# Banded attention with its bias and sink added by TensorE in PSUM, and shorter lags between the engines

### Which function is being tuned?

```python
def banded_sink_attention(q, k, v, sinks, rel_bias):
    ...
    s = jnp.einsum('bnqhgd,bnkhd->bnhgqk', qb, k_band) * (HEAD_DIM ** -0.5)
    dist = qi[:, None] + BLOCK - kj[None, :]
    in_window = (dist >= 0) & (dist < WINDOW)
    bias = rel_bias[t5_causal_bucket(dist)]
    s = jnp.where(mask, s + bias, NEG_INF)
    m = jnp.maximum(jnp.max(s, axis=-1, keepdims=True), sink)
    p = jnp.exp(s - m)
    probs = p / (jnp.sum(p, axis=-1, keepdims=True) + jnp.exp(sink - m))
    o = jnp.einsum('bnhgqk,bnkhd->bnqhgd', probs, v_band)
...
h = h + attn @ w_o
h = h + swiglu_ffn(rmsnorm(h, norm_ffn), w_up, w_down)   # then the final rmsnorm
```

### What was edited?

Each unit's bias tile gets a 193rd column that holds the sink. TensorE first writes bias and sink into the score's PSUM bank (identity times the bias tile) and then adds the score onto its first 192 columns. VectorE takes the row maximum from PSUM over 193 columns, and ScalarE takes the exponential from PSUM over 193 columns, whose row sum holds the sink's share. The separate bias addition, sink minimum, sink exponential and sink sum are gone. The query copies are four on VectorE and four on ScalarE. Two bias products stand ahead of the first score; transposes follow a score by two steps instead of four, and value products by three instead of five.

```diff
-        bias, _ = place("bias", [P, BAND_UNITS, MID], F32)
+        bias, _ = place("bias", [P, BAND_UNITS, MID + 1], F32)
...
-        b_p = tmp[:, :, 0:MID]
+        b_p = tmp[:, :, 0:MID + 1]
...
+        def band_q_places(kv, part):
+            src = turned_part(kv // 2)[64 * part:64 * part + 64, 2 * (kv % 2):2 * (kv % 2) + 2, :]
+            return src, bq[64 * (kv % 2):64 * (kv % 2) + 64, kv // 2, part:GROUP:2, :]
...
-            pe.wait_ge(turn_read, 2)
-            for s in range(BAND_UNITS + 5):
+            def band_bias(s):
+                u = BAND_U0 + s
+                if s == 0:
+                    pe.wait_ge(bias_masked, 2)
+                if s >= 3:
+                    pe.wait_ge(probs, u - 2)
+                mm(ps[:, S_BANK[u % 3], 0:MID + 1], ident, bias[:, s, :], start=True, stop=False, skip_group_check=True)
+            def band_scores(s):
+                u = BAND_U0 + s
+                kv, pair = s // 2, s % 2
+                p0 = 64 * (kv % 2)
+                if kv == 0:
+                    pe.wait_ge(turn_read, 1)
+                elif kv == 2:
+                    pe.wait_ge(turn_read, 2)
+                mm(ps[:, S_BANK[u % 3], 0:MID],
+                   bq[p0:p0 + 64, kv // 2, 2 * pair:2 * pair + 2, :].rearrange("p g q -> p (g q)"),
+                   bk[p0:p0 + 64, kv // 2, :], start=False, stop=True, skip_group_check=True).then_inc(scores, 1)
+            def band_turns(v):
+                u = BAND_U0 + v
+                pe.wait_ge(band_scaled, v + 1)
+                pe.wait_ge(turned_copied, u - 1)
+                for b in range(2):
+                    ins = nc.tensor.transpose(ps[0:B_ROWS, PT_BANK[u % 2], b * P:(b + 1) * P],
+                                              b_p[:, u % 4, b * B_ROWS:(b + 1) * B_ROWS], ident)
+                ins.then_inc(probs_turned, 1)
+            def band_values(v):
+                u = BAND_U0 + v
+                kv = v // 2
+                pe.wait_ge(turned_copied, u + 1)
+                for e in range(2):
+                    for b in range(2):
+                        c = b * P + e * OWN
+                        ins = mm(ps[64 * e:64 * e + 64, O_BANK[v // 4], v * OWN:(v + 1) * OWN],
+                                 bv[0:B_ROWS, b, kv * B_D:(kv + 1) * B_D], b_pt[0:B_ROWS, u % 2, c:c + OWN],
+                                 start=b == 0, stop=b == 1, skip_group_check=True)
+                ins.then_inc(pv_done, 1)
+            band_bias(0)
+            band_bias(1)
+            for s in range(BAND_UNITS + 3):
                 if s < BAND_UNITS:
-                    u = BAND_U0 + s
-                    kv, pair = s // 2, s % 2
-                    p0 = 64 * (kv % 2)
-                    pe.wait_ge(max_ready, u - 2)
-                    mm(ps[:, S_BANK[u % 3], 0:MID],
-                       bq[p0:p0 + 64, kv // 2, 2 * pair:2 * pair + 2, :].rearrange("p g q -> p (g q)"),
-                       bk[p0:p0 + 64, kv // 2, :], start=True, stop=True).then_inc(scores, 1)
-                v = s - 4
-                if 0 <= v < BAND_UNITS:
-                    u = BAND_U0 + v
-                    pe.wait_ge(band_scaled, v + 1)
-                    pe.wait_ge(turned_copied, u - 1)
-                    for b in range(2):
-                        ins = nc.tensor.transpose(ps[0:B_ROWS, PT_BANK[u % 2], b * P:(b + 1) * P],
-                                                  b_p[:, u % 4, b * B_ROWS:(b + 1) * B_ROWS], ident)
-                    ins.then_inc(probs_turned, 1)
-                v = s - 5
-                if 0 <= v < BAND_UNITS:
-                    u = BAND_U0 + v
-                    kv = v // 2
-                    pe.wait_ge(turned_copied, u + 1)
-                    for e in range(2):
-                        for b in range(2):
-                            c = b * P + e * OWN
-                            ins = mm(ps[64 * e:64 * e + 64, O_BANK[v // 4], v * OWN:(v + 1) * OWN],
-                                     bv[0:B_ROWS, b, kv * B_D:(kv + 1) * B_D], b_pt[0:B_ROWS, u % 2, c:c + OWN],
-                                     start=b == 0, stop=b == 1, skip_group_check=True)
-                    ins.then_inc(pv_done, 1)
+                    band_scores(s)
+                if s + 2 < BAND_UNITS:
+                    band_bias(s + 2)
+                if 0 <= s - 2 < BAND_UNITS:
+                    band_turns(s - 2)
+                if s >= 3:
+                    band_values(s - 3)
...
-            for s in range(BAND_UNITS + 7):
+            act.wait_ge(tok_turned, 2)
+            for kv in (2, 3):
+                for part in range(2):
+                    src, to = band_q_places(kv, part)
+                    if (kv, part) == (3, 1):
+                        act.wait_ge(turn_read, 1)
+                    ins = A_(to, src, ACT.Copy, scale=B_D ** -0.5)
+            ins.then_inc(turn_read, 1)
+            def band_exp(s):
+                u = BAND_U0 + s
+                act.wait_ge(max_ready, u + 1)
+                act.wait_ge(probs_turned, u - 3)
+                A_(b_p[:, u % 4, :], ps[:, S_BANK[u % 3], 0:MID + 1], ACT.Exp, bias=band_max[:, s:s + 1],
+                   accum_out=band_sum[:, s:s + 1]).then_inc(probs, 1)
+            def band_copy(v):
+                u = BAND_U0 + v
+                act.wait_ge(probs_turned, u + 1)
+                act.wait_ge(pv_done, u - 1)
+                A_(b_pt[0:B_ROWS, u % 2, :], ps[0:B_ROWS, PT_BANK[u % 2], 0:2 * P], ACT.Copy).then_inc(turned_copied, 1)
+            for s in range(BAND_UNITS + 4):
                 if s < BAND_UNITS:
-                    u = BAND_U0 + s
-                    act.wait_ge(max_ready, u + 1)
-                    A_(b_p[:, u % 4, :], b_p[:, u % 4, :], ACT.Exp, bias=band_max[:, s:s + 1],
-                       accum_out=band_sum[:, s:s + 1])
-                    A_(sink_exp[:, s:s + 1], sinks[:, s:s + 1], ACT.Exp, bias=band_max[:, s:s + 1]).then_inc(probs, 1)
+                    band_exp(s)
+                v = s - 2
+                if 0 <= v < BAND_UNITS:
+                    band_copy(v)
                 v = s - 4
-                if 0 <= v < BAND_UNITS:
-                    u = BAND_U0 + v
-                    act.wait_ge(probs_turned, u + 1)
-                    act.wait_ge(pv_done, u - 1)
-                    A_(b_pt[0:B_ROWS, u % 2, :], ps[0:B_ROWS, PT_BANK[u % 2], 0:2 * P], ACT.Copy)\
-                        .then_inc(turned_copied, 1)
-                v = s - 5
-                if 0 <= v < BAND_UNITS and v % 4 == 3:
+                if v == 3 or v == BAND_UNITS - 1:
...
+            pool.wait_ge(gate_b_in, 16 * 3)
+            nc.gpsimd.tensor_copy(bias[:, :, MID], sinks[:]).then_inc(bias_masked, 1)
...
-            for g in range(2):
-                dve.wait_ge(tok_turned, g + 1)
-                for kv in (2 * g, 2 * g + 1):
-                    for part in range(2):
-                        src, to = slice(64 * part, 64 * part + 64), slice(64 * (kv % 2), 64 * (kv % 2) + 64)
-                        ins = V.tensor_scalar(bq[to, kv // 2, part:GROUP:2, :],
-                                              turned_part(g)[src, 2 * (kv % 2):2 * (kv % 2) + 2, :], B_D ** -0.5, None, ALU.mult)
-                ins.then_inc(turn_read, 1)
-            dve.wait_ge(bias_masked, 1)
-            def then(ins):
-                ins.then_inc(dve_step, 1)
-                me.n += 1
-                return me.n
-            for s in range(BAND_UNITS + 2):
-                v = s - 2
-                unit, last = s < BAND_UNITS, 0 <= v < BAND_UNITS
-                u = BAND_U0 + s
-                if unit:
-                    nm = band_max[:, s:s + 1]
-                    dve.wait_ge(scores, u + 1)
-                    dve.wait_ge(probs_turned, u - 3)
-                    biased = then(V.tensor_tensor(b_p[:, u % 4, :], ps[:, S_BANK[u % 3], 0:MID], bias[:, s, :], ALU.add))
-                if last:
-                    rs = band_sum[:, v:v + 1]
-                    dve.wait_ge(probs, BAND_U0 + v + 1)
-                    summed = then(V.tensor_tensor(rs, rs, sink_exp[:, v:v + 1], ALU.add))
-                if unit:
-                    dve.wait_ge(dve_step, biased)
-                    row_max = then(V.tensor_reduce(nm, b_p[:, u % 4, :], axis=AX.X, op=ALU.max, negate=True))
-                if last:
-                    dve.wait_ge(dve_step, summed)
-                    inverse = then(V.reciprocal(rs, rs))
-                if unit:
-                    dve.wait_ge(dve_step, row_max)
-                    V.scalar_tensor_tensor(nm, sinks[:, s:s + 1], -1.0, nm, ALU.mult, ALU.min).then_inc(max_ready, 1)
-                if last:
-                    dve.wait_ge(dve_step, inverse)
-                    at = b_p[:, (BAND_U0 + v) % 4, :]
-                    V.tensor_scalar(at, at, rs, None, ALU.mult).then_inc(band_scaled, 1)
+            dve.wait_ge(tok_turned, 1)
+            for kv in (0, 1):
+                for part in range(2):
```

(27 more changed lines are left out.)

### Where does the old version spend its time?

The page is one execution under the profiler, slowest core; times in us unless marked ns, Lnnn a source line. Parts: engine busy times, 40 slices in busy tenths (PEclk is TensorE's granted clock), DMA queues, the critical chain, the costliest instruction groups (busy, mean ns, idle before and its releaser), DMA issues. The chain is left out here.

```text
span 895.2 us, 14004 instructions; the slowest of 8 cores (884.1 to 895.2 us)
## 1 busy us (share of the span) xinstructions
PE 835.8 (93%) x5492; PEld 710.4 (79%) x5492; DVE 561.1 (63%) x1009; ACT 441.0 (49%) x831; POOL 10.7 (1%) x17
## 2 busy tenths in 40 slices
PE   4999999988999989999999989977999999979996
PEld 4867887877889789999999978777999999833332
DVE  4654656748666668999897775467877777450001
ACT  6561423437555536654565644466666655331220
POOL 1000200000000000000000000000000000000000
PEclk9999998969899999999999999988999999978999
DMA  8826511217355226665666578529987776797995
GB/s 267 234 81 117 120 34 50 93 48 234 113 180 182 97 71 189 212 222 201 213 210 213 186 191 215 141 58 287 347 281 236 242 234 232 242 340 226 334 331 175
DMA packets 54865, 171.84 MB, mean 192 GB/s; under 512 B 6880, under 2 KB 15024, under 8 KB 54800
## 3 DMA queue, kind: packets, MB, share of 16 engines
q1 hardware_dynamic: 53744, 167.59, 58.3%
q0 software_dynamic: 1056, 3.36, 2.7%
HBM read 168.29 MB, written 2.64 MB: 191 GB/s over the span
## 5 line engine op out<-in xcount | busy, mean ns | idle before, releaser
L1793 DVE TENSOR_TENSOR w_lo<-raw,w_hi 128x1024 fp32r<-128x1024 f32 x177 | 216.2, 1228 | 27.8 <-ACT w_hi L1340 26.1
L1340 ACT ACTIVATE w_hi<-raw 128x1024 fp32r<-128x1024 f32 x177 | 184.4, 1048 | 51.7 <-PE ps L814 35.3
L738 PE MATMUL ps<-h_x,w_hi 128*128 128x448 f32 (+1 forms) x624 | 196.9, 379 | 6.4 <-DVE h_x L2259 3.8
L740 PE MATMUL ps<-h_x,w_lo 128*128 128x224 f32 (+1 forms) x624 | 164.7, 264 | 0.0
L738 PE MATMUL ps<-a_x,w_hi 128*128 128x448 f32 x448 | 142.8, 378 | 1.7 <-DVE w_lo L1793 1.1
L738 PEld LDWEIGHTS ps<-h_x,w_hi 128*128 128x128 f32 x624 | 120.4, 193 | 14.2 <-issue 4.0
L740 PEld LDWEIGHTS ps<-h_x,w_lo 128*128 128x128 f32 x624 | 122.4, 196 | 0.0
L740 PE MATMUL ps<-a_x,w_lo 128*128 128x224 f32 x448 | 117.9, 263 | 0.0
L738 PE MATMUL ps<-mid_x,w_hi 128*128 128x384 f32 x352 | 103.1, 366 | 3.2 <-DVE mid_x L2277 2.2
L738 PEld LDWEIGHTS ps<-a_x,w_hi 128*128 128x128 f32 x448 | 83.9, 187 | 10.5 <-DVE w_lo L1793 1.6
L740 PE MATMUL ps<-mid_x,w_lo 128*128 128x192 f32 x352 | 89.2, 254 | 0.0
(11 more groups left out here) (319 smaller groups left out, 1294.0 us busy)
## 6 DMA issues: line engine op xcount, KB each, us to landing
raw<-in_weights SPq DMA_DIRECT2D x195, 512.0 KB, 4.6
raw_more<-in_weights SPq DMA_DIRECT2D x55, 512.0 KB, 8.0
raw_last<-in_weights SPq DMA_DIRECT2D x30, 512.0 KB, 10.3
raw_token<-in_weights SPq DMA_DIRECT2D x16, 512.0 KB, 13.7
raw_hidden<-in_weights SPq DMA_DIRECT2D x9, 512.0 KB, 10.8
rep<-glu_rows SPq DMA_DIRECT2D x28, 99.5 KB, 3.2
band_bias<-bias_rows POOLq DMA_DIRECT2D x1, 1536.0 KB, 18.2
h<-in_x_past SPq DMA_DIRECT2D x2, 576.0 KB, 13.3
```

The lines of the kernel that those rows point to most:

```text
L738: mm(ps[:, o % 4, 0:2 * n].rearrange("p (a n) -> p a n", a=2), w_hi[:, t % RING, s], both(k), start=first, stop=False, skip_group_check=True)
L740: return mm(ps[:, o % 4, 0:n], w_lo[:, t % RING, s], x_hi[:, k, c0:c0 + n], start=False, stop=last, skip_group_check=True)
L1340: A_(w_hi[:, t % RING, :], raw_tile(t), ACT.Copy).then_inc(w_hi_ready, 1)
L1793: V.tensor_tensor(w_lo[:, t % RING, :], raw_tile(t), f32(w_hi[:, t % RING, :]), ALU.subtract)\
```

### How fast was the old version?

| | us |
|---|---|
| median of 3 runs (range) | 897.04 (895.08 to 898.0) |
| profiled execution's own time | 896.98 |
| its span on the slowest core (all cores) | 895.2 (884.1 to 895.2) |
| TensorE busy | 835.8 (93%) |
| VectorE busy | 561.1 (63%) |
| ScalarE busy | 441.0 (49%) |
| last band_q product to first band_out product, slowest core | 788.0 to 810.1 |
| granted TensorE clock, slowest core: 790 to 792, 792 to 794, 794 to 812 | 1.00, 0.85, 0.50 |
| mean granted TensorE clock, all cores | 0.958 to 0.968 |

### Did it help?

The edit saved 0.52% of the run time.

The changed kernel takes 893.4 us (median of 20 runs) against 897.82 us for the kernel before (20 runs): a ratio of 0.9948, 95% interval 0.993 to 0.9965, or about 4.7 us less (3.1 to 6.3). In the profiled executions the slowest core's span went from 895.2 to 891.7 us.

What follows compares the result with a forecast made beforehand. TensorE's clock in the banded attention decides, with the weight stream capping the gain: 4 to 5 us, with 1.2 us of copies 5 to 6, band_out up to 2 more; taken as 5.5 us, so 891.5 us, range 887 to 899.

Steps and rivals of the forecast that it cites:

- the step on which the forecast rested: Banded attention: two bias products fill TensorE's idle time before the first score; a TensorE busy most of the stage may not slow.
- The price of a unit: TensorE in the banded attention: about 1.3 us per unit at full clock, scores 0.31 us each; 3.1 us at half clock.
- 3 us of waits: Banded attention, first score to last output: some 3 us of waits on top of about 11 us of work.
- First score to last output: Banded attention: about 11 us of work plus some 3 us of waits, against 18 us before; 4 to 5 us gained.
- band_out gains too: Output projection after the attention: its 8.97 us, begun at clock 0.50, may lose up to 2 us more.
- The weight stream gives part of the gain back: Weight stream around 808 to 814 us: earlier band_out frees slots one for one, only until the pause of about 6 us closes.
- The term that it put at nothing: Behind band_out: the forecast named no loss there; behind the closed pause the stream runs at full rate to the end.
- The way to the other side: Attention: clock falls at 793 us, 18 us of half-clock work left, stage ends near 811.5 us, kernel about 899 us; no own chance given.

### Why was the prediction right, and which step missed?

The forecast was 891.5 us, 5.5 us less, in a range of 887 to 899 us; measured were 893.4 us and 4.4 to 4.7 us less. "The stage" is the attention, from the first read of the query projection's result to the first product of the output projection band_out.

- **Main cause: TensorE's clock stays at its full level through the attention.** This was the step on which the forecast rested (that two bias products would fill TensorE's idle time ahead of the first score, and that a busy TensorE would not be slowed), and it held: the granted clock is 1.00 throughout, against 0.50 from about five microseconds into the stage before, and the stage takes 15.9 us instead of 22.0 us though TensorE does eight products more. With the query copies alone put back on one engine, TensorE idles 1.49 us, the clock falls, and the stage takes 24.9 us; the lighter work of VectorE and ScalarE is still in that kernel, and it shows no gain over the one before (ratio 1.0017, 0.9963 to 1.0071; the mean of its cores' spans is 3.6 us longer). The Trainium skill, "TensorE: Matmul & The Clock Gate", Part 1, says that the throttled clock is the default and that recent activity releases it, between 1.2 and 2.4 GHz. The trace agrees on the two levels, 0.50 and 1.00, and band_out's products are followed by a rise; the attention's own products, which kept TensorE busy for 2.00 of 2.00 us at half clock in the kernel with the copies put back, are not.
- **Not the clock alone.** The clock stayed up through the whole attention only with all three parts together: products that fill the idle time, the split copies, and the lighter work with the shorter lags. With eight unused products of 128 x 193 added to the kernel before, the clock falls and the stage takes 25.4 to 26.9 us. With the change but without its bias products it falls, 18.9 to 19.3 us. With the eight unused products and the split copies in the kernel before, all work and the long lags kept, it falls late, behind a wait of 1.01 us for a copy, 20.6 to 21.2 us. At half clock the lighter engines, the earlier copies and the shorter lags together are worth about 3 us of stage (22.0 to 19.1 us, without bias products). Lighter work and shorter lags were never tried one without the other, so their shares stay open.
- **The price of a unit was mis-sized, and the sum came out by luck of two errors.** The forecast took three scores in 0.92 us as 0.31 us each and a unit as 1.3 us of TensorE. A score takes 0.52 us and a bias product 0.52 us at full clock, and a unit 1.65 us (scores start at 794.40, 796.05 and 797.70 us): eight units are 13 us, not 11. The forecast's 3 us of waits are nearly absent, since TensorE is busy almost without a break. First score to last output is 13.6 us (18.5 before), against the 14 us forecast. The 0.92 us was for three scores back to back; why they cost less there than in turn with other products was not tried.
- **band_out gains too, as said.** Up to 2 us were forecast; it fell from 8.97 to 7.11 us, because it starts at full clock.
- **The weight stream gives part of the gain back, as said.** The forecast let the gain through only until the stream's pause of about 6 us was closed. The pause (DMA share 0.22 between 808 and 816 us before) closed entirely: the stream now runs at a share near 1.00 from 790 to 870 us, 315 to 338 GB/s in stretches of 20 us. Attention and band_out became 7.7 us shorter, and the last stage 2.3 us longer (21.2 to 23.5 us in the mean; 22.7 to 28.2 us on the slowest core, where TensorE's waits for weights grew from 1.3 to 4.9 us and the clock fell behind them). That leaves 5.4 us, near the 5.5 us forecast. This is read from the two traces. With half of the last stage's weights left out of the stream, that stage runs in 19.06 us of unbroken products and the two kernels are 6.9 us apart (about plus or minus 2.5); but that was in a set of runs in which ffn_up1 ran slower, and in which a kernel with all its weights (the changed one without its bias products) did not wait for them either, so it does not show the cap. The Trainium skill, "DMA: Bandwidth & Descriptors", Bandwidth, gives about 358 GB/s to a core when both of a memory domain stream; the stream here stays a little under that.
- **What was missing.** The forecast of 5.5 us is 0.8 to 1.1 us more than measured. The term that it put at nothing is a loss of 1.2 us behind band_out. It did not foresee that the clock, now high, would dip later instead: on four of eight cores it falls to 0.50 behind the gap of residual and norm between band_out and ffn_up1, and that stretch takes 12.0 or 13.5 us instead of 10.3, 1.2 us in the mean. Why these four cores and not the others was not tried. (7.7 less 2.3 less 1.2 is 4.2 us, near the 4.4 to 4.7 us measured.)
- **The way to the other side** was a clock that falls as before, with a kernel of 899 us. The kernel with the copies put back shows that state, with a stage 2.9 us longer than before where the forecast had about 1.4. Its time on the slowest core is not told apart from that of before; the mean of its cores' spans is 3.6 us longer (about plus or minus 1.6).

### What carries over to other kernels?

Here a stage of small dependent products was priced by the level of TensorE's clock more than by its work. In such a stage look at the granted clock and at TensorE's idle time just ahead of the fall, and close that hole first, with useful products if there are any. Moving a bias addition and a sink term onto TensorE cost 0.52 us per unit here and paid for itself because it also helped to keep the clock: the stage takes 15.9 us with the eight products and 19.1 us without. The same kernel with 1.2 us of copies put back ahead of the first score had lost all of it. Where a stream of weights pauses for want of free slots, read what the last stage waits for before you count on a gain larger than the pause: here the pause was about 6 us, and 5.4 of 7.7 us got past the last stage.

### What did the runs show that was not expected?

- Removing eight products from TensorE made its stage 3 us longer (15.9 to about 19.1 us).
- A hole of 1.35 to 1.49 us followed by unbroken products was still followed by a fall of the clock, 0.9 to 2.7 us after the hole's end, on all eight cores of both kernels that had it; and once down, the clock stayed at 0.50 through the rest of the attention, though TensorE was busy in nearly all of it (2.00 of 2.00 us in window after window in the kernel with the copies put back, 788 to 806 us on core 0). It rose only in band_out's products.
- The attention stage is the same on all eight cores within 0.1 us while the clock stays up (15.9 us). With the added products it varies by core (25.4 to 26.9 us), as the moment of the fall does. In the kernel before it does not, 22.0 us on every core, though the clock falls anywhere from 4.3 to 5.4 us into it: until about the fifth unit TensorE was waiting for the other engines there, so the moment cost nothing; that reason is argued and was not tried.
